# A hybrid attention block on eight cores: four sequences emitted stage by stage, or all operations ordered by a list scheduler in the source

**Profile.** One profiled execution on the slowest core, in us unless ns is written; L12 is line 12 of the kernel. 1 busy time (PEld: TensorE's weight loads), 2 busy tenths in 40 slices (PEclk: granted clock), 3 DMA queues, 4 the chain that ended last, 5 costly groups with the idle time before them and its releaser, 6 DMA issues.

```text
span 10037.4 us, 162765 instructions; the slowest of 8 cores (10002.9 to 10037.4 us)
## 1 busy us (share of the span) xinstructions
PE 6969.3 (69%) x45344; PEld 3278.1 (33%) x45344; DVE 5220.1 (52%) x14130; ACT 4658.9 (46%) x9893; POOL 718.5 (7%) x850
## 2 busy tenths in 40 slices
PE   0667878577676787756757678766776677785677
PEld 0334433223233343222324344322323444332232
DVE  8244377365525447727632535753672443674555
ACT  0226589332215658823321575862232265794322
POOL 0000000022100000003200000000230000000222
PEclk9857855579977775569977786557997678555899
DMA  0200000244320000033421000013332000001342
GB/s 14 59 7 1 14 1 2 61 76 86 73 46 1 1 14 2 1 86 64 88 78 27 1 2 14 1 28 86 72 66 77 16 1 11 5 2 53 78 87 60
DMA packets 144525, 367.33 MB, mean 37 GB/s; under 512 B 14336, under 2 KB 14976, under 8 KB 143136
## 3 DMA queue, kind: packets, MB, share of 16 engines
q0 software_dynamic: 96128, 186.01, 11.4%
q1 hardware_dynamic: 47520, 170.90, 5.0%
HBM read 475.74 MB, written 67.11 MB: 54 GB/s over the span
## 4 chain that ended last, share of the span: by engine, by line
PE 40%; DVE 29%; issue 13%; ACT 8%; DMA 7%; DVEq 2%; ACTq 0%; SPq 0%; POOL 0%; POOLq 0%
PE ps L356 37%; DVE arena L381 15%; DVE arena L372 10%; ACT arena L369 6%; DMA arena<-w_up_r 3%; PE ps L359 3%; DMA arena<-out 3%; DVEq L133 2%; DVE arena L387 1%; ACT arena L385 1%; DVE arena L376 1%; DMA arena<-w_out_r 1%; DVE arena L404 1%; DMA arena<-w1r 1%; ACT L369 1%
## 5 line engine op out<-in xcount | busy, mean ns | idle before, releaser
L356 PE MATMUL ps<-arena 128*128 128x512 bf16 (+7 forms) x43168 | 6731.6, 302 | 1725.2 <-DVE arena L372 451.0
L356 PEld LDWEIGHTS ps<-arena 128*128 128x128 bf16 (+1 forms) x43168 | 3104.5, 105 | 5326.0 <-issue 3810.5
L369 ACT ACTIVATE arena<-arena 128x4 f32<-128x4 f32 (+8 forms) x3264 | 1355.2, 445 | 2671.2 <-DVE arena L372 1554.6
L372 DVE TENSOR_TENSOR arena<-arena 128x256 f32<-128x256 f32 (+12 forms) x3745 | 1511.4, 407 | 438.8 <-ACT arena L369 129.3
L369 ACT ACTIVATE arena<-ps 128x512 bf16<-128x512 f32 (+3 forms) x2736 | 1331.3, 534 | 716.0 <-PE ps L356 574.6
L369 ACT ACTIVATE arena<-ps,arena 128x512 bf16<-128x512 f32 (+4 forms) x2688 | 1295.4, 547 | 666.5 <-PE ps L356 638.7
L372 DVE TENSOR_TENSOR arena<-ps,arena 128x256 f32<-128x256 f32 (+5 forms) x2064 | 874.7, 424 | 1365.9 <-PE ps L356 856.8
L359 PE MATMUL ps<-arena 128*128 128x128 bf16 (+2 forms) x2176 | 382.9, 308 | 1326.1 <-DVE arena L381 895.1
L381 DVE SCALAR_TENSOR_TENSOR arena<-ps,arena 128x511 f32<-128x511 f32 (+1 forms) x1408 | 1055.4, 750 | 219.4 <-ACT arena L961 129.3
L381 DVE SCALAR_TENSOR_TENSOR arena<-arena 128x1 f32<-128x1 f32 (+4 forms) x1848 | 741.1, 401 | 205.7 <-DVE arena L392 17.1
L376 DVE TENSOR_SCALAR arena<-ps 128x4 f32<-128x4 f32 (+1 forms) x560 | 183.8, 328 | 1180.2 <-PE ps L356 1180.0
(11 more groups left out here) (27 smaller groups left out, 642.5 us busy)
## 6 DMA issues: line engine op xcount, KB each, us to landing
arena<-w_up_r POOLq DMA_DIRECT2D x352, 256.0 KB, 4.8
arena<-x SPq DMA_DIRECT2D x128, 512.0 KB, 4.3
out<-arena SPq DMA_DIRECT2D x128, 512.0 KB, 2.9
arena<-w_down_r POOLq DMA_DIRECT2D x8, 5632.0 KB, 40.0
arena<-out SPq DMA_DIRECT2D x64, 512.0 KB, 4.4
arena<-w_in_r POOLq DMA_DIRECT2D x116, 256.0 KB, 4.3
arena<-w1r POOLq DMA_DIRECT2D x4, 2048.0 KB, 14.3
arena<-w_out_r POOLq DMA_DIRECT2D x4, 2048.0 KB, 15.6
```

Source lines behind the costliest of these rows:

```text
L356: S.op('pe', lambda e, o=out, l=lhsT, rr=rhs, s0=start, s1=stop, sk=skip: e.matmul(o, lhsT=l, rhs=rr, start=s0, stop=s1, skip_group_check= ...
L369: S.op('act', lambda e, o=out, i=in_, f=func, k=kw: e.activation(out=o, in_=i, func=f, **k), r=r, w=w)
L372: S.op(eng, lambda e, o=out, a=in0, b=in1, p=op: e.tensor_tensor(out=o, in0=a, in1=b, op=p), r=r, w=w)
```

**Starting point.**

| | before |
|---|---|
| median of 3 runs | 10066.2 us (10040.29 to 10191.32) |
| span of the profiled execution (slowest core) | 10037.4 us |
| spans of the 8 cores in it | 10002.9 to 10037.4 us |
| mean granted TensorE clock, slowest core | 0.739 of full speed |
| TensorE matmul busy | 6969.3 us (69%), 45344 instructions |
| TensorE weight load busy (overlaps it) | 3278.1 us (33%) |
| VectorE busy | 5220.1 us (52%), 14130 instructions |
| ScalarE busy | 4658.9 us (46%), 9893 instructions |
| GpSimd busy | 718.5 us (7%) |
| chain that ended last | TensorE 40%, VectorE 29%, issue 13%, ScalarE 8%, DMA 7% |
| HBM read, written by this core | 475.74 MB, 67.11 MB |

**Computes.**

```python
def _nsa(q, kc, vc, ks, vs, kw, vw, gates, ...):     # 8 heads in 2 key/value groups
    k_cmp = _compress(kc, pos_k, k_w1, k_w2)          # 127 compressed blocks of 32 tokens, stride 16
    v_cmp = _compress(vc, pos_v, v_w1, v_w2)
    logit_c = einsum('bgrtd,bgnd->bgrtn', q, k_cmp) * scale + bias_c
    p_cmp = _masked_softmax(logit_c, dist_c >= 0)
    o_cmp = einsum('bgrtn,bgnd->bgrtd', p_cmp, v_cmp)
    imp = einsum('bgrtn,nj->bgtj', p_cmp, overlap)    # importance of each block of 64 keys
    score = where(causal_blk, imp + where(forced, FORCED_BONUS, 0.0), NEG_INF)
    top_val, sel_idx = lax.top_k(score, 8)
    ...                                               # o_sel: softmax over the 8 chosen blocks
    ...                                               # o_win: softmax over the last 512 keys
    return gates[0] * o_cmp + gates[1] * o_sel + gates[2] * o_win

def _stick_breaking(q, k, v):                         # 8 heads, strictly causal
    z = einsum('bhqd,bhkd->bhqk', q, k) * scale
    log_rest = where(mask, log_sigmoid(-z), 0.0)
    after = lax.cumsum(log_rest, axis=3, reverse=True) - log_rest
    a = where(mask, exp(log_sigmoid(z) + after), 0.0)
    out = einsum('bhqk,bhkd->bhqd', a, v)

def reference(x, ...):
    proj = rms_norm(x, norm1_w) @ w_in                # 1024 -> 2840
    mixed = concat(head_rms_norm(o_nsa), head_rms_norm(o_sb))
    h = x + mixed @ w_out                             # 1024 -> 1024
    up = rms_norm(h, norm2_w) @ w_up                  # 1024 -> 2 * 2816
    up = causal_depthwise_conv_width_3(up) + conv_b
    gate, val = up[..., :2816], up[..., 2816:]
    h = h + (silu(gate) * val) @ w_down               # 2816 -> 1024
    return rms_norm(h, final_norm_w)
```

**Modification.** Operations are no longer emitted where they are written. They are recorded as tasks with a priority, an estimated duration and the buffers that they read and write; a list scheduler then plays the five engines and fixes the order of each engine for all four sequences at once. The barriers between stages are replaced by fences on the buffers that share memory.

```diff
+def list_schedule(tasks):
...
+    for i in range(n):
+        if npred[i] == 0:
+            _hpush(events, (0.0, 1, i))
+    while events:
+        now = events[0][0]
+        while events and events[0][0] <= now + 1e-9:
+            _, kind, i = _hpop(events)
+            if kind == 0:
...
+                            _hpush(events, (ready_t[j], 1, j))
+                else:
+                    _hpush(avail[t.eng], (t.prio, i))
+        for ei, e in enumerate(ENGS):
+            if idle[e] and avail[e]:
+                _, i = _hpop(avail[e])
+                t = tasks[i]
+                order.append(i)
+                log.append((now, now + t.cost, e, t.prio, i))
+                end = now + t.cost
+                idle[e] = False
+                busy[e] += t.cost
+                _hpush(events, (end, 0, ei))
+                if t.nbytes:
+                    d0 = max(dma_free[0], end)
+                    dma_free[0] = d0 + t.nbytes / 2.4e5
+                    fin = d0 + 2.0 + t.nbytes / 1.2e5
+                else:
+                    fin = end + (0.12 if e == 'pe' else 0.0)
+                for j in succ[i]:
+                    npred[j] -= 1
+                    lat = 0.0 if (tasks[j].eng == e and e == 'pe') else 0.1
+                    f = end if lat == 0.0 else fin + lat
+                    ready_t[j] = max(ready_t[j], f)
+                    if npred[j] == 0:
+                        _hpush(events, (max(now, ready_t[j]), 1, j))
+    assert len(order) == n, (len(order), n)
...
+    def flush(self):
+        tasks, self.rec = self.rec, None
+        order = list_schedule(tasks)
+        for i in order:
+            t = tasks[i]
+            if t.eng == 'fence':
+                self.fence(*t.ops[0])
+            elif t.nbytes:
+                out, in_, slot, r, w = t.ops[0]
+                self.dma(t.eng, out, in_, slot, r, w)
+            else:
+                for (fn, r, w) in t.ops:
+                    self.op(t.eng, fn, r, w)
 
```

```diff
+    c['c_blk'] = np.where(np.arange(2048)[None, :] // 64 == np.arange(32)[:, None], NEG, 0.0).astype(np.float32)
...
+    def sb_item(Q, hp, c, k_, ring):
+        def go(p0):
...
+            zk = [('ps', zb), ('ps', zb + 1)]
+            ck = [('ps', 4), ('ps', 5)]
+            hs = [lo64, hi64]
+            at(p0, 0)
+            for e in range(2):
+                mm(psf(zb + e)[:, lo:512], ksbT[hs[e], hp, 128 * c:128 * c + 128], qsT[hs[e], hp, lo:512], True, not diag, [('kb', c // 4, hp), ('qs', hp)], [zk[e]], half=True)
+            if diag:
+                for e in range(2):
+                    mm(psf(zb + e)[:, lo:lo + 128], ident, strict, False, True, ['ident', 'strict'], [zk[e]])
+            act(E[:, :, lo:512], PSA[:, zb:zb + 2, lo:512], AF.Exp, zk, [kE])
+            act(SP[:, :, lo:512], E[:, :, lo:512], AF.Ln, [kE], [kS], bias=1.0)
+            at(p0, 1)
+            for e in range(2):
+                mm(psf(4 + e)[:, lo:512], tri, SP[:, e, lo:512], first, c == 0, ['tri', kS], [ck[e]], skip=True)
+            act(X[:, :, lo:512], PSA[:, 4:6, lo:512], AF.Exp, ck, [kX], scale=-1.0)
+            tt('dve', X[:, :, lo:512], E[:, :, lo:512], X[:, :, lo:512], ALU.mult, [kE, kX], [kX])
+            at(p0, 1.5)
+            if c > 0:
+                for e in range(2):
+                    mm(psf(4 + e)[:, lo:512], trix, SP[:, e, lo:512], False, False, ['trix', kS], [ck[e]], skip=True)
+            at(p0, 2)
+            for e in range(2):
+                mm(psf(6)[hs[e], lo:512], vS[:, c, 128 * hp + 64 * e:128 * hp + 64 * e + 64], X[:, e, lo:512], first, c == 0, [kX, ('vs', c // 4)], [('ps', 6)], skip=True, half=True)
+            if c == 0:
+                ob, ko = osb[hp % 2], ('osb', hp % 2)
+                cp('dve', ob, psf(6), [('ps', 6)], [ko])
+                tt('dve', rsd, ob, ob, ALU.mult, [ko], ['rsd'])
...
+                S.brk()
```

```diff
+    def att_item(Q, g, rp, branch, segs, first, last, k_, ring):
+        def go(p0):
...
+            hi = 128 * (max(sg[2] for sg in segs) + 1)
+            at(p0, 0)
+            ops = []
+            for (c, t0, t1) in segs:
+                for e in range(2):
+                    if branch == 1:
+                        ops.append((e, ksA[0:96, g, 128 * c:128 * c + 128], qa[0:96, hh[e], 128 * t0:128 * t1 + 128], 128 * t0, 128 * t1 + 128, [('ks', c // 4), 'ksM', 'qa', ('qm', g)], False))
+                    else:
+                        ops.append((e, kwA[64 * e:64 * e + 64, g, c // 4 % 2, 128 * (c % 4):128 * (c % 4) + 128], qe(e, hh[0], 128 * t0, 128 * t1 + 128), 128 * t0, 128 * t1 + 128, [('kw', c // 4 % 2), qk[e]], True))
+            for e in range(2):
+                for (c, t0, t1) in segs:
+                    a0, a1 = max(t0, c - 4 * Q), min(t1, c + 1 - 4 * Q)
...
+            act(pt[:, :, lo:hi], PSA[:, zb:zb + 2, lo:hi], AF.Exp, zk, [pk])
+            at(p0, 2)
+            st0 = first
+            for e in range(2):
+                O = psf(OB + e).rearrange("p (a c) -> p a c", a=4)
+                st1 = st0
+                for (c, t0, t1) in segs:
+                    for tl in range(t0, t1 + 1):
+                        mm(O[:, tl, 0:65], pt[:, e, 128 * tl:128 * tl + 128], vAll[:, c, 0 if branch == 1 else 1, g, :], st1, False, [pk, ('va', c // 4)], [okeys[e]], skip=True)
+                        st1 = False
+            if last:
+                at(p0, 2)
...
+    def win_segs(Q):
+        if Q == 0:
+            return [[(0, 0, 3)], [(1, 1, 3)], [(2, 2, 3)], [(3, 3, 3)]]
+        return [[(4 * Q - 4, 0, 0), (4 * Q + 1, 1, 3)], [(4 * Q - 3, 0, 1), (4 * Q + 2, 2, 3)], [(4 * Q - 2, 0, 2), (4 * Q + 3, 3, 3)],
+                [(4 * Q - 1, 0, 3)], [(4 * Q, 0, 3)]]
+
```

```diff
+        for Q in range(4):
+            claim('n')
+            claim('wtb')
+            RN, RS = [6, 7], [2, 3, 7]
+            nh = (4, 1, 1, 1)[Q]
+            early = Q < 2
+            fills = [(projs_units(Q, RN, ['dve', 'act']) + projqk_units(Q, range(nh), RN, ['dve', 'act']), 0.0, 0.85)]
+            if early:
+                claim('x0')
...
+            claim('s')
+            units = projqk_units(Q, range(nh, 4), RS, ['dve'])
+            if Q < 3:
...
+                units += [cu[0]] + ([] if early else norm1_units(b, Q + 1, RS)) + projn_units(Q + 1, RS, ['act', 'dve'] if Q == 0 else ['dve']) + [c_1] + cu[2:]
...
+                units += out_seq(b, range(12), RS, True)
+            weave(sb_items(Q, RS), [(units, 0.0, F1[Q])], RS)
+        wstate['mlp'] = 0
```

```diff
+    def up_items(b, blk):
+        items = []
+        for j in range(22):
+            def go(p0, j=j):
+                n_ = j % 2
+                for which, accs, fc in ((0, accg, j), (1, accv_, 22 + j)):
+                    wch, wk = w_get()
+                    pb = 4 * n_ + 2 * which
+                    gk = [('ps', pb), ('ps', pb + 1)]
+                    for half in range(2):
+                        at(p0, 0)
+                        c0 = 1024 * blk + 512 * half
+                        for dc in range(8):
+                            mm(psf(pb + half), wch[:, dc, :], u2T[:, dc, c0:c0 + 512], dc == 0, dc == 7, [wk] + [('u2', i) for i in range(c0 // 128, c0 // 128 + 4)], [gk[half]])
+                    G = PSA[:, pb:pb + 2, :].rearrange("p a b -> p (a b)")
+                    ac, ak = accs[n_], ('acc', which, n_)
+                    act(ac, G, AF.Identity, gk + ['convp'], [ak], bias=convp[:, fc, 3:4], scale=convp[:, fc, 2:3])
+                    stt('dve', ac[:, 1:1024], G[:, 0:1023], convp[:, fc, 1:2], ac[:, 1:1024], ALU.mult, ALU.add, gk + ['convp', ak], [ak])
+                    stt('dve', ac[:, 2:1024], G[:, 0:1022], convp[:, fc, 0:1], ac[:, 2:1024], ALU.mult, ALU.add, gk + ['convp', ak], [ak])
+                    if blk == 0:
+                        cp('dve', halo[:, fc, :], G[:, 1022:1024], gk + [ak], [('halo', fc)])
+                    else:
+                        stt('dve', ac[:, 0:2], halo[:, fc, :], convp[:, fc, 0:1], ac[:, 0:2], ALU.mult, ALU.add, [('halo', fc), 'convp', ak], [ak])
+                        stt('dve', ac[:, 0:1], halo[:, fc, 1:2], convp[:, fc, 1:2], ac[:, 0:1], ALU.mult, ALU.add, [('halo', fc), 'convp', ak], [ak])
+                    w_issue()
+                act(accg[n_], accg[n_], AF.Silu, [('acc', 0, n_)], [('acc', 0, n_)])
+                tt('pool', actT(j), accg[n_], accv_[n_], ALU.mult, [('acc', 0, n_), ('acc', 1, n_)], [('act', j)])
```

```diff
         for blk in range(2):
...
-        A.release(m_seq)
+            weave(up_items(b, blk), [], [])
+            last = blk == 1 and b + 1 < nseq
+            weave(down_items(b, blk), [(prelude(b + 1, RP), 0.0, 1.0)] if last else [], [])
+    S.flush()
```

More of the change, by code:

```diff
@@ L21, with __init__, _hpush, _hpop @@
 NWS = 5
+class Task:
+    def __init__(self, eng, prio, grp, cost, r, w, ops):
+        self.eng, self.prio, self.grp, self.cost, self.r, self.w, self.ops = eng, prio, grp, cost, r, w, ops
+        self.nbytes = 0
+def _hpush(h, x):
+    h.append(x)
+    i = len(h) - 1
+    while i > 0:
```

(119 more changed lines are left out.)

1285 lines of the change are left out of this document (712 added, 573 removed).

**Forecast.** No engine bounded a whole sequence before: each stage waited on its own chain. Per sequence 560 + 525 + 520 plus 60 is 1665 us; four and 100 of start-up give 6760, put at 6850 us, range 6300 to 7550.

**Effect.** Run time went down by 43.4%.

The changed kernel takes 5703.1 us (median of 4 runs, 5694.2 to 6263.8) where the kernel before takes 10073.5: a ratio of 0.566, 95% interval 0.564 to 0.568. This chip has a second, slower state that falls on some executions of any kernel; ratios and traces here, and the runs that are said to count, are of undisturbed ones.

The account below looks back on a forecast made before the run.

Parts of the forecast that it names:

- sparse attention: Sparse attention stage: mask products, transposes and padded projections go; about 525 us per sequence stay, with projections inside.
- MLP: MLP stage: 2112 matmuls at 232 ns are 490 us; wider VectorE instructions let TensorE bind, about 520 us per sequence.
- stick-breaking: Stick-breaking stage: ScalarE about 440 us; TensorE some 600 us at clock 0.50 or 450 at 0.75; about 560 us.
- edges: Each sequence: 60 us added to the three stage times for edges and refills.
- start-up: Before the sequences, where VectorE builds the bias: 200 us taken off, 100 us of start-up left.
- an order that would not hold exactly: Whole kernel: the fixed order will not hold exactly on the chip; with the clock doubt, 6760 becomes 6850 us.
- dense work might not lift the clock: Attention: dense work moved in may not raise TensorE's clock; a reason for 6850 us instead of 6760.
- The slower side: Whole kernel: fixed order stalls on late results and weight chunks loaded four times, clock 0.50; near 10800 us, chance 0.02.

**Why the prediction was wrong: direction right, sparse attention and MLP too large.**

**What was forecast.** 6850 us (6300 to 7550): four sequences of 525 us sparse attention, 560 us stick-breaking, 60 us edges and 520 us MLP, 100 us start-up, and 90 us for an order that would not hold exactly. Measured were 5703 us: per sequence about 360 us sparse attention, 540 us stick-breaking, 55 us for the rest of the output projection and 450 us MLP, and 72 us around the sequences. So sparse attention makes 4 x 165 = 660 us of the miss, the MLP 4 x 70 = 280, stick-breaking 4 x 20 = 80, the start-up 28, the edges 20, and the 90 were not needed.

**The step that failed: sparse attention at its old busy share and clock.** The forecast took TensorE's 189 busy us of 250 at clock 0.82 and kept 525 us of such time, projections included. That is 525 x 0.76 x 0.82 = 326 us of work at full clock, and of the work it was nearly right: in the changed kernel the 364 us of sparse attention hold 290. Wrong was the rate. TensorE is busy 85% of the stage at clock 0.94, 0.80 of its full speed, where the forecast kept 0.62. It took the busy share and the clock of the kernel before as properties of the stage and said outright that dense work might not lift the clock.

**The clock is no property of the stage.** It follows what TensorE is given. With three useless matmuls more in each stick-breaking item of the kernel before, the clock in that stage rose from 0.50 to 0.97, and 829 us of added TensorE work cost nothing (10057 against 10063 us). In the changed kernel the clock is 0.96 over the span and 0.8 or more in each of 40 slices. The Trainium skill, page "TensorE: Matmul & The Clock Gate", section "What's actually happening", says that the throttled clock is the default and that activity releases it; the trace agrees, as far as 0.50 and 0.97 in the same stretch show it. TensorE "76% busy at 0.50" in stick-breaking was 38% of its full speed by multiplication and about half of it by this run, so most of the work to be moved in there had room.

**The stick-breaking term was right by luck.** It gave TensorE 600 us at clock 0.50 or 450 at 0.75, which is 300 to 340 us of work at full clock, made TensorE the engine that binds, and came to 560 us. Measured are 540 us, but with 423 us of work at clock 0.94. That work at the forecast's clocks would have taken 560 to 850 us. Two errors went against each other: too little work, too low a clock.

**But a higher clock was not the gain.** I first took it for the main cause. With the woven work behind the attention items the kernel took 6716 us, not the 7600 that a fallen clock would have given; and with useless matmuls in the gaps the clock rose from 0.897 to 0.944 and the time from 6716 to 6907 us. What sets the length of stick-breaking is ScalarE with its hand-overs. Without woven work the full items of two heads start 3.0 us apart, and ScalarE's three passes over one cost 3.1 us (it overlaps their ends a little); the stage then spans 459 us with ScalarE busy in 396 of them, where the forecast had 440, with the right price (1.05 us for 1024 columns; measured 1018 to 1054 ns). With woven work in it the items start 3.4 us apart and the stage spans 515. Before, full items of one head started 1.75 us apart, 3.5 for two. So by itself a pair of heads and a key chunk gained 0.5 us; the rest of what the stage gained is the work that it now carries along. What sets the length of sparse attention, where TensorE is busy 85% and ScalarE 70%, was not isolated.

**The MLP.** 2112 matmuls at 232 ns were 490 us, plus 30 for waits. They take 216 ns back to back (456 us), and TensorE is never idle in the middle of a block: busy 130.00 of 130 us. That VectorE's wider instructions let TensorE bind was right (1282 ns for 1023 columns instead of 2 x 750): split again, they and their neighbours cost 10 us in each up part. The forecast kept waits at the edges that the order without barriers removes: the next sequence's first projections fill the last down part.

**The slower side.** It was feared that a fixed order would stall the engines on late results and on weight chunks that are now loaded four times. HBM reads rose from 476 to 598 MB, and TensorE waited 47 us in all for projection weights. The order held well enough on the chip to keep TensorE busy 88% of the span.

**The main cause of the measured outcome** is that TensorE is fed all the time: busy 88% of the span at clock 0.96, against 69% at 0.74. By busy time times granted clock in windows of 20 us, its work at full clock is almost the same, 4849 us against 5299; it was 53% of the span and is 85%. The 5299 understate the work at clock 0.50: with the useless matmuls in it the kernel before shows 6352, and less their 829 that is 5523. So of the 4370 us saved only 450 to 670 are TensorE work that is gone. Three things feed it, each measured by itself:
- The order that a played schedule gives. The changed kernel in plain priority order took some 7550 us instead of 5703, and the kernel before, list-ordered between its old barriers, took 8685 instead of about 10070. That is 1400 to 1850 us, the largest of the three.
- Projections, norms and output projection inside attention, where ScalarE leaves TensorE room: 1013 us (6716 against 5703).
- Instructions of 1024 columns on ScalarE, VectorE and GpSimd: some 410 us (6113 against 5703), about 310 of them in attention.

These overlap and need not add up. The changed kernel's priorities are the same in both of its orders and may suit the played one better, so part of the 1850 us may be theirs (not tested); the 1400 us of the kernel before are free of that, but rest on one run. About 230 us more are the start-up (301 us before, 72 now), where the bias table was built on VectorE. Taken as a plain sum with the 1400, this leaves some 1300 of the 4370 us. They belong to what was not run by itself: the new forms of stick-breaking and sparse attention, which take sums and scalings off VectorE (5220 to 3127 us busy), and the overlap across stages at their edges. The share of each stays open.

**What to carry to other kernels.**

Read TensorE's busy share times its granted clock: 76% at 0.50 is 38%. With many small matmuls that is a lower bound (here it was about half once the clock rose). What is added beside an engine that binds may cost nothing and raise the clock by itself. So put dense work into such stages, and size them by the engine that binds and by TensorE's work at full clock, not by TensorE's busy share and clock in the old kernel. Where several engines hand over to each other, let a played schedule with estimated durations fix the order: a task placed in an in-order queue before its data are there stops everything behind it, which cost 620 us of waits at transposes alone.

**What the runs showed that I had not expected.**

- The clock of the stick-breaking stage went from 0.50 to 0.97 by adding 3 matmuls of 512 columns to each item (full ones start 1.75 us apart; my expectation had 1.6), with next to no change of its length (563 and 568 us).
- Matmuls that use half of the array, issued in pairs, overlap. In the changed kernel's timeline, four of full size and four of half size behind each other (two products with the values on 64 columns of the array, then two score matmuls on 64 rows):

```profile
2320.54 1.03 PE L521 MATMUL ps<-arena 128*128 128x512 bf16 x4 [0.50 <-ACT arena L534]
2321.74 0.73 PE L521 MATMUL ps<-arena 128*64 128x512 bf16 x4 [0.17 <-DVE arena L541]
```

The starts of single instructions in the trace tell it plainly. The four full ones start 0.22 us apart. The two value products start 3 ns apart, the two score matmuls 0.34 us after them, again 3 ns apart. Over the run the median distance inside such pairs is 3 ns, and of full ones that follow each other 215 ns. The group's busy time does not tell this (20.9 us for 102 is 0.20 each), because in so short a burst the latency of the last one, 0.38 to 0.40 us, counts.
- TensorE's own new form of stick-breaking has 1.6 times the matmul columns per head and chunk (four products of 512 columns where there were two, four of 64 and four of one), and the stage is no longer for it: 563 us from first to last item before, 459 now without woven work and 515 with it.
